# Two transformer blocks in one kernel: feed-forward turns of both tiles together, latent attention in head pairs

### Which function is being tuned?

```python
# feed-forward of either block (x: 256 x 1024)
h = h + (silu(u @ ffn_w_gate) * (u @ ffn_w_up)) @ ffn_w_down

# block 2, one product cut into its parts
c_q, c_kv, k_rope, g_q, g_k, g_v, g_lr, g_og, gate_a, gate_b = split(u @ w_in)
q = (rmsnorm(c_q) @ w_uq).reshape(S, 8, 96)        # 64 plain + 32 rotated columns
q_rope = apply_rope(q[..., 64:])
kv = (rmsnorm(c_kv) @ w_ukv).reshape(S, 8, 128)    # k_nope, v
k = concat(k_nope, apply_rope(k_rope) for all heads)
p = softmax(where(causal, q @ k.T * 96 ** -0.5, -inf))
y_a = (p @ v) @ w_o
log_a = log_sigmoid(g_lr @ w_gate2 + b_gate) / 16  # decay of GLA
mix = sigmoid(gate_a) * y_a + sigmoid(gate_b) * (gla(...) @ gla_w_o)
```

### Which lines change?

In both feed-forward layers, both tiles of a piece are turned in one visit, after the first strip of tile 1 of the next product. In the first block, the two turns of q_b share a slot, and the turn of the differential heads moves two slots forward, into slots that already hold a visit. In the second block, the first product (`latent`) takes its eight strips per tile as six and two in place of five and three; the turns of the gate's low-rank part join those of the latent, and the first q/k turn of GLA joins the decay sums. The rotation of q, and the copy of the rotated k to all heads, become a DVE step of their own, `rotate`, two slots and one slot before the last of `gate_a2`; GLA's last steps move one slot back. The latent attention goes two items at a time. For the first tile's two pairs (128 keys) both items share one `aux` bank, one copy and one semaphore wait. Shares come first in a slot on every engine. Near the end of `gla_v_og`, ACT skips the weight splitting that it would do behind the last two strips, and DVE that behind the last.

```diff
     def ffn(up, down, tag, nxt):
         run(f"{up}0", [4, 4], {(0, 1): [do("stats", tag, 0)], (0, 2): [do("norm_turn", tag, 1)],
-                               (1, 0): [do("stats", tag, 1)], (1, 7): [do("ffn_turn", f"{up}0", 0)]})
-        for j in range(1, 5):
-            after = {(1, 0): [do("ffn_turn", f"{up}{j - 1}", 1)], (1, 7): [do("ffn_turn", f"{up}{j}", 0)]}
-            run(f"{up}{j}", [4, 4], after)
-        run(f"{up}5", [4, 4], {(0, 3): [do("ffn_turn", f"{up}4", 1)], (1, 7): [do("ffn_turn", f"{up}5", 0)]})
-        after = {(1, 1): [do("ffn_turn", f"{up}5", 1)]}
+                               (1, 0): [do("stats", tag, 1)]})
+        for j in range(1, 6):
+            run(f"{up}{j}", [4, 4], {(1, 0): [do("ffn_turn", f"{up}{j - 1}", t) for t in range(TOKS)]})
+        after = {(1, 0): [do("ffn_turn", f"{up}5", t) for t in range(TOKS)]}
...
-    q[0].append(do("q_b_turn", 0))
-    q[1].append(do("q_b_turn", 1))
+    q[0] += [do("q_b_turn", 0), do("q_b_turn", 1)]
...
-            q[20 + i // 4].append(do("turn_y", "da", i // 4))
+            q[18 + i // 4].append(do("turn_y", "da", i // 4))
...
-    FIRST_OF = ("q_b_turn", "k_b_turn", "pv", "da_out", "heads_out", "turn_p", "combine", "share", "pair", "score",
+    FIRST_OF = ("share", "q_b_turn", "k_b_turn", "pv", "da_out", "heads_out", "turn_p", "combine", "pair", "score",
                 "da_norm", "da_heads", "turn_y")
...
-    run("latent", [5, 3], {(0, 1): [do("stats", "mix2", 0)], (0, 3): [do("norm_turn", "mix2", 1)],
-                           (1, 1): [do("stats", "mix2", 1)], (1, 6): [do("gate_lr_turn", 0)]})
-    run("gla_qk", [4, 4], {(0, 0): [do("latent_turn", 0)], (0, 2): [do("gate_lr_turn", 1)],
-                           (1, 0): [do("latent_turn", 1)], (1, 2): [do("decay_logits")],
-                           (1, 7): [do("decay_sums")]})
+    run("latent", [6, 2], {(0, 1): [do("stats", "mix2", 0)], (0, 3): [do("norm_turn", "mix2", 1)],
+                           (1, 1): [do("stats", "mix2", 1)]})
+    run("gla_qk", [4, 4], {(0, 0): [do("gate_lr_turn", 0), do("latent_turn", 0)],
+                           (1, 0): [do("gate_lr_turn", 1), do("latent_turn", 1)], (1, 2): [do("decay_logits")],
+                           (1, 7): [do("decay_sums"), do("gla_qk_turn", 0)]})
     g = [[] for _ in range(16)]
-    g[0] = [do("gla_qk_turn", 0), do("gla_decay", 0)]
+    g[0] = [do("gla_decay", 0)]
     g[1] = [do("gla_qk_turn", 1), do("gla_decay", 1)]
...
-    g[13] = [do("gla_output", 0)]
-    g[14] = [do("gla_output", 1)]
-    g[15] = [do("gla_heads", 0)]
+    g[13] = [do("rotate", 0)]
+    g[14] = [do("gla_output", 0), do("rotate", 1)]
+    g[15] = [do("gla_output", 1)]
     mm("gla_v_og", 4, g[0:8], 1, 2)
     run("uq", [3])
     run("ukv", [2])
     mm("gate_a2", 4, g[8:16], 1, 2)
     m = [[] for _ in range(16)]
-    m[0] = [do("mla_turn", 0), do("gla_heads", 1)]
-    m[1] = [do("mla_turn", 1)]
-    m[2] = [do("turn_y", "gla", 0)]
-    m[3] = [do("turn_y", "gla", 1)]
-    for i in range(8):
-        m[i + 2].append(do("score", "mla", i))
-        m[i + 3].append(do("share", "mla", i))
-        m[i + 4].append(do("turn_p", "mla", i))
-        m[i + 5] += [do("pv", "mla", i), do("heads_out", "mla", i)]
+    m[0] = [do("mla_turn", 0), do("gla_heads", 0)]
+    m[1] = [do("mla_turn", 1), do("gla_heads", 1)]
+    m[2] = [do("turn_y", "gla", 0), do("turn_y", "gla", 1)]
+    for k, (sc, sh, tp, pv) in enumerate(((2, 3, 4, 6), (4, 5, 6, 7), (6, 7, 8, 10), (8, 10, 12, 14))):
+        for i in (2 * k, 2 * k + 1):
+            m[sc].append(do("score", "mla", i))
+            m[sh].append(do("share", "mla", i))
+            m[tp].append(do("turn_p", "mla", i))
+            m[pv] += [do("pv", "mla", i), do("heads_out", "mla", i)]
...
+        def paired(kind, i):
+
+            return kind == "mla" and i < 4
+
+        def first_col(kind, i, hb):
+
+            return 256 * (i % 2) + 128 * hb if paired(kind, i) else 256 * hb
...
+                elif kind == "turn_p" and paired(a[0], a[1]):
+                    kind, i = a
+                    if i % 2 == 0:
+                        marks["turned_out", ("p", kind, i)] = counts["turned_out"] + 1
+                        return
+                    act.wait_ge(*at("turned", ("p", kind, i)))
+                    if i >= 2:
+                        act.wait_ge(*at("pv_done", (kind, i - 2)))
+                    nc.scalar.activation(
+                        probs_T[kind].rearrange("p i (h n) -> p i h n", h=2)[:, :, :, 0:P],
+                        aux[bank_of[kind, i]].rearrange("p (i h n) -> p i h n", i=2, h=2), ACT.Copy)\
+                        .then_inc(*tick("turned_out", ("p", kind, i)))
...
+                    if st[1:3] == ("gla_v_og", TOKS - 1) and st[3] >= KD - 2:
                         continue
...
+                if name != "uq":
+                    dve.wait_ge(*at("mm_done", (name, t)))
...
+                    wait_pair = paired(kind, i) and i % 2 == 0
+                    if wait_pair or not paired(kind, i):
+                        into(bank)
                     for hb in range(2):
-                        m = nc.tensor.matmul(aux[bank][:, hb * 256:hb * 256 + n], att_q(kind, hb, i),
+                        m = nc.tensor.matmul(scores(kind, i, hb), att_q(kind, hb, i),
                                              att_k(kind, hb, i), start=True, stop=True)
+                    if wait_pair:
+                        marks["scored", (kind, i)] = counts.get("scored", 0) + 1
+                        return
                     m.then_inc(*tick("scored", (kind, i)))
...
+                            d = P * (i % 2) if paired(kind, i) else 0
+                            m = nc.tensor.matmul(aux[bank][hb * HD:hb * HD + HD, d:d + P], v[:, kt, c:c + HD],
                                                  probs_T[kind][:, i % 2, hb * 256 + kt * P:hb * 256 + (kt + 1) * P],
                                                  start=(kt == 0), stop=(kt == kts - 1))
-                            if kt == kts - 1:
+                            if kt == kts - 1 and not (paired(kind, i) and i % 2 == 0):
...
+                elif kind == "rotate":
+                    t, = a
+                    dve.wait_ge(*at("acc_act", ("uq", t)))
+                    q = row[:, t, 0:768].rearrange("p (h d) -> p h d", h=MLA_H)[:, :, NOPE:MLA_QK]
+                    c = cos2[:, t, :, :].rearrange("p a b -> p (a b)").rearrange("p (o d) -> p o d", o=1)\
+                        .to_broadcast([P, MLA_H, ROPE])
+                    s = sin[:, t, :].rearrange("p (o d) -> p o d", o=1).to_broadcast([P, MLA_H, 16])
+                    A = rt[:, 0, :, :, :].rearrange("p h a d -> p h (a d)")
+                    B = rt[:, 1, :, :, :].rearrange("p h a d -> p h (a d)")
+                    then(nc.vector.tensor_tensor(A, q, c, ALU.mult))
+                    then(nc.vector.tensor_tensor(B[:, :, 0:16], q[:, :, 16:32], s, ALU.mult))
+                    then(nc.vector.tensor_tensor(B[:, :, 16:32], q[:, :, 0:16], s, ALU.mult))
+                    then(nc.vector.tensor_tensor(q[:, :, 0:16], A[:, :, 0:16], B[:, :, 0:16], ALU.subtract))
+                    signal(nc.vector.tensor_tensor(q[:, :, 16:32], A[:, :, 16:32], B[:, :, 16:32], ALU.add),
+                           "vec", ("q_rotated", t), True)
+                    k = klr[:, t, 0:ROPE].rearrange("p (o d) -> p o d", o=1)\
+                        .to_broadcast([P, MLA_H, ROPE])
+                    signal(nc.vector.tensor_copy(ktm[:, t, :, NOPE:MLA_QK], k), "vec", ("k_rotated", t))
...
+                    if st[1:4] == ("gla_v_og", TOKS - 1, KD - 1):
+                        continue
```

More of the change, by code:

```diff
@@ L544, in program @@
                 continue
+            elif kind == "score" and paired(*a) and a[1] % 2:
+                bank_of[tuple(a)] = bank_of["mla", a[1] - 1]
             elif kind in ("score", "turn_y", "q_b_turn", "k_b_turn", "gla_output"):
@@ L548, in program @@
                 bank_of[key] = b
-                busy_until[b] = last_use[key] if kind == "score" else i
+                busy_until[b] = last_use["mla", a[1] | 1 if paired(*a) else a[1]] if kind == "score" else i
         def scores(kind, i, hb):
             if kind == "mla":
-                return aux[bank_of[kind, i]][:, hb * 256:hb * 256 + att_keys(kind, i)]
+                c = first_col(kind, i, hb)
+                return aux[bank_of[kind, i]][:, c:c + att_keys(kind, i)]
             return aux[bank_of[kind, i - i % 2 + hb]][:, i % 2 * 256:i % 2 * 256 + SEQ]
@@ L857, in step @@
                     qt, n = divmod(i, 4)
+                    if paired(kind, i):
+                        if i % 2 == 0:
+                            marks["turned_high", ("heads", kind, i)] = counts["turned_high"] + 1
+                            return
+                        act.wait_ge(*at("pv_done", (kind, i)))
+                        nc.scalar.activation(yT[0][:, n - 1:n + 1, qt * P:(qt + 1) * P],
```

(53 more changed lines are left out.)

### What did one profiled run look like?

The page is one execution under the profiler, slowest core; times in us unless marked ns, Lnnn a source line. Parts: engine busy times, 40 slices in busy tenths (PEclk is TensorE's granted clock), DMA queues, the critical chain, the costliest instruction groups (busy, mean ns, idle before and its releaser), DMA issues.

```text
span 760.5 us, 10179 instructions
## 1 busy us (share of the span) xinstructions
PE 751.5 (99%) x3847; PEld 618.9 (81%) x3847; DVE 481.9 (63%) x744; ACT 402.9 (53%) x610; POOL 55.1 (7%) x129
## 2 busy tenths in 40 slices
PE   9999999999999999999999999999999999999997
PEld 7887877888888888888898887877888888888886
DVE  5586767566855655765386886566765565656643
ACT  5646766544653535544378555667355454444522
POOL 1100100000460000000032000200002000000000
PEclk9999999999999999999999999999999999999999
DMA  8856363555755655645575463452554655655641
GB/s 313 267 193 218 116 191 116 191 177 165 229 168 185 213 163 177 219 153 181 154 247 156 134 214 112 118 164 85 188 185 162 206 177 174 203 188 155 211 139 56
DMA packets 57199, 134.32 MB, mean 177 GB/s; under 512 B 7815, under 2 KB 13246, under 8 KB 57150
## 3 DMA queue, kind: packets, MB, share of 16 engines
q1 hardware_dynamic: 56496, 132.14, 53.6%
q10 hardware_dynamic: 654, 1.53, 0.6%
HBM read 132.60 MB, written 1.05 MB: 176 GB/s over the span
## 4 chain that ended last, share of the span: by engine, by line
PE 90%; DVE 4%; ACT 3%; issue 2%; POOL 0%; ACTq 0%; DVEq 0%; POOLq 0%
PE acc L1077 80%; PE aux L1002 4%; PE aux L1142 1%; ACT weights_high L669 1%; PE aux L1173 1%; ACT probs L824 1%; PE acc L1068 1%; DVE probs L1652 1%; PE aux L1275 1%; DVE probs L1615 1%; PE aux L1195 0%; PE aux L991 0%; PE aux L1204 0%; DVE gates L1438 0%; DVE weights_low L1362 0%
## 5 line engine op out<-in xcount | busy, mean ns | idle before, releaser
L1077 PE MATMUL acc<-weights_high,h_high 128*128 128x512 f32 (+1 forms) x720 | 231.7, 397 | 1.0 <-ACT k_latent L748 0.8
L1362 DVE SCALAR_TENSOR_TENSOR weights_low<-weights_raw,gain_columns,weights_high 128x1024 fp32r<-128x1024 f32 (+3 forms) x189 | 218.4, 1190 | 13.9 <-ACT weights_high L669 13.7
L1077 PE MATMUL acc<-weights_high,h_low 128*128 128x512 f32 (+1 forms) x720 | 224.5, 388 | 0.0
L1077 PE MATMUL acc<-weights_low,h_high 128*128 128x512 f32 (+1 forms) x720 | 223.9, 387 | 0.0
L669 ACT ACTIVATE weights_high<-weights_raw,gain_columns 128x1024 fp32r<-128x1024 f32 (+3 forms) x188 | 195.4, 1075 | 20.6 <-DMA weights_raw<-in_w_in_dram 8.9
L1077 PEld LDWEIGHTS acc<-weights_low,h_high 128*128 128x128 f32 x720 | 134.4, 188 | 28.0
L1077 PEld LDWEIGHTS acc<-weights_high,h_low 128*128 128x128 f32 x720 | 134.2, 188 | 27.8 <-DVE h_low L1381 0.4
L1077 PEld LDWEIGHTS acc<-weights_high,h_high 128*128 128x128 f32 x720 | 129.6, 188 | 28.5 <-issue 4.7
L1359 DVE TENSOR_TENSOR weights_low<-weights_raw,weights_high 128x1024 fp32r<-128x1024 f32 x68 | 81.0, 1220 | 35.6 <-ACT weights_high L669 35.5
L669 ACT ACTIVATE weights_high<-weights_raw 128x1024 fp32r<-128x1024 f32 x68 | 69.7, 1057 | 49.6 <-DMA weights_raw<-in_ffn_w_down_dram 21.3
L1851 POOL TENSOR_SCALAR stats<-stats 128x1 f32<-128x1 f32 (+1 forms) x15 | 7.7, 511 | 614.5 <-ACT row L682 285.5
(11 more groups left out here) (267 smaller groups left out, 678.1 us busy)
## 6 DMA issues: line engine op xcount, KB each, us to landing
weights_raw<-in_w_in_dram SPq DMA_DIRECT2D x59, 512.0 KB, 5.2
weights_raw<-in_w_gate_dram SPq DMA_DIRECT2D x44, 256.0 KB, 3.3
weights_raw<-in_w_up_dram SPq DMA_DIRECT2D x44, 256.0 KB, 4.1
weights_raw<-in_w_down_dram SPq DMA_DIRECT2D x22, 512.0 KB, 4.7
weights_raw<-in_ffn_w_gate_dram SPq DMA_DIRECT2D x44, 256.0 KB, 3.4
weights_raw<-in_ffn_w_up_dram SPq DMA_DIRECT2D x44, 256.0 KB, 4.2
weights_raw<-in_ffn_w_down_dram SPq DMA_DIRECT2D x22, 512.0 KB, 4.9
weights_raw<-in_w_out_dram SPq DMA_DIRECT2D x16, 512.0 KB, 4.6
```

What stands on the lines that cost most here:

```text
L1077: i = nc.tensor.matmul(acc[:, 2 * t + b, 0:width], lhs[:, k0, sl], w[:, u % RING, base + d:base + d + width], start=(kt == 0 and n == 0), ...
L1362: i = nc.vector.scalar_tensor_tensor(lo[:, u % RING, c], raw[:, u % RING, c], gcol[:, g:g + 1], hi[:, u % RING, c].bitcast(F32), ALU.mult, ...
```

### How fast was the old version?

| | before |
|---|---|
| device time, median of three runs | 762.38 us |
| profiled execution's own time | 762.25 us |
| its span in the profile | 760.5 us |
| TensorE (PE) busy | 751.5 us, 99% |
| DVE busy | 481.9 us, 63% |
| ACT busy | 402.9 us, 53% |
| chain that ended last, by engine | PE 90%, DVE 4%, ACT 3%, issue 2% |
| granted TensorE clock, mean share of full speed | 0.998 |

### What was expected?

TensorE, 99% busy, was taken as the bound. Merged feed-forward pairs -0.5, nine further visits -0.45, waits -0.6 and a new wait +0.4 summed to about -1.2 us, so 761.2 us, range 758.9 to 762.6.

### Faster or slower?

Run time went down by 0.87%.

The kernel takes 755.93 us (median of four runs, 755.73 to 756.01) where the kernel before takes 762.42 us beside it: 6.5 us less, ratio 0.9913 with a 95% interval of 0.9901 to 0.9924. The prediction was 761.2 us, in a range of 758.9 to 762.6.

A forecast was written before the change was run, and what follows sets the result against it.

The forecast's parts named there:

- TensorE bounds the kernel: Where the change acts, TensorE is busy 99% of the span, so only what takes its time or makes it wait counts.
- A merged pair of feed-forward visits gives back 0.04 us: Feed-forward layers: two small visits cost 0.97 us, one double visit 0.93; twelve merged pairs give 0.5 us.
- Waits give back 0.6 us: TensorE's idle times for k_latent's copy (0.8 us) and a probs_T copy (0.4 us) shrink, 0.6 us less in the sum.
- Half of the 0.8 us ahead of gate_a2 goes: Wait for k_latent's copy: fewer weight splits ahead and the rotation moved from between two evictions remove perhaps half of 0.8 us.
- A new wait of 0.4 us at the third head pair: Latent attention, two 256-key heads: scores, exponentials and shares bunched into about three products before the turn, 0.4 us allowed.
- About 0.45 us for nine further visits: Gate-rank and q/k turns, q_b, differential heads and latent attention lose about nine visits, estimated at 0.3 to 0.6 us together.
- The strongest way to the other side: Bunched pair's shares queue behind DVE weight splits; TensorE waits at two turns, some 2 us, giving 763 us; slower had chance 0.12.

The follow-up runs named there:

- the rotation and its neighbours alone: Kernel before with q's rotation as its own step, GLA's output steps one slot later and weight splits behind gla_v_og's last strips skipped: 760.64 us against 762.57.

### Why was the prediction wrong?

The kernel went from 762.42 to 755.93 us, 6.5 us less, where 761.2 us, 1.2 us less, was forecast. **Main cause:** TensorE lost waits, by a new order of steps on DVE and ACT, far more than it lost visits. With shares first in their slot, the rotation moved out of the eviction and a few steps shifted, and no visit taken away, the kernel took 758.60 us against 762.59: 4.0 of the 6.5 us. Most of the other 2.5 us lies in the two feed-forward layers and in the product gla_o beside the latent attention, some 1.2 us each by the start times of the products, and part of that is waits again.

- *TensorE bounds the kernel: right.* It ran the same 3847 matmuls in both, and the other engines worked as long as before.
- *A merged pair of feed-forward visits gives back 0.04 us, since transposes cost their own time: right.* The feed-forward pieces with one double visit in place of two small ones took 0.04 to 0.07 us less each. With the feed-forward part alone the kernel took 761.20 us against 762.57. That is more than the 0.5 us that the sum has for the twelve pairs: by the stages the two layers lost 1.1 us, and about half of it is a wait of 0.3 us per layer at the visit behind the last piece's fourth strip. There, before, DVE made tile 0's low copy ahead of emptying tile 1's accumulator; merged, the emptying comes first. This half is read from the traces; moving that visit alone, unmerged, changed nothing (762.59 against 762.59 us), so its position was not the cause.
- *Waits give back 0.6 us: the term that failed.* It was built on two waits of the profile's list (0.8 us for a copy named k_latent, 0.4 us for one of the turned probabilities). Half of the first is 0.4 us; the prediction does not say where the other 0.2 us come from. It passed over a wait of 0.3 us that the list has at GLA's first output step, and put at nothing every wait that the list lacks. Both listed waits, and that third one, are gone from the list of the kernel after. The time from one product's start to the next shows more: 0.4 to 0.5 us at each of two visits of the neighbourhood attention, of which the list had nothing. DVE's shares stood there behind a copy that waited for ACT, 1.35 us idle. Shares first in the slot, and nothing else, took 762.57 to 760.90 us, and the 0.4 us for the turned probabilities is not in that kernel's list. The Trainium skill states in "PSUM — Partial Sum Buffer", section "Engine vs sequencer instructions", that the queues of ScalarE and VectorE are strictly first in, first out; the trace agrees, by that idle time with the shares' input ready.
- *Half of the 0.8 us ahead of gate_a2 goes: mis-sized.* All of it went, 0.9 us from start to start, with 0.4 us ahead of it in uq and 0.8 us behind it in gate_a2, for which the sum had nothing: the rotation and its neighbours alone took the kernel from 762.57 to 760.64 us. The copy that the list names was not the one that was late. It was DVE's copy of v out of the first tile's accumulator, which ended 0.1 us before TensorE went on, behind five rotation operations and a weight split.
- *A new wait of 0.4 us at the third head pair: right in kind, but it hangs on the order.* With the pairs alone, the shares at their old place, TensorE sat idle 0.77 us there and the kernel took 762.10 us against 762.57. In the kernel after, with shares first, that turn follows the product ahead of it without a wait. The forecast had no term for the order of the shares.
- *About 0.45 us for nine further visits: shown in part only.* Three of them went with the pairs alone, 0.5 us and not clear of no difference, of which the runs cannot say how much was the visits and how much waits. The other six were not taken away by themselves.
- *No term at all* had the six and two strips of the latent product. There a wait of about 0.4 us went from the trace, and a new one of 0.4 us came: by the trace, the second tile's gate turn now waits for the first tile's low copy. This was not tried by itself.
- *The strongest way to the other side*, waits of 2 us at the pairs, did not come.

### What carries over to other kernels?

Where TensorE looks 99% busy, don't take its idle time for its waits: compare the start-to-start times of like visits, and ask of each long one which copy it needed. Look then at the order on the engine that makes this copy: a short operation whose input is ready, put ahead of one that waits for another engine, was worth more here (1.7 us) than twelve visits taken away (1.4 us). And an eviction that the next product needs goes ahead of copies that have time.

### What did the runs show of the hardware beyond what was expected?

A wait can hide in TensorE's busy time. Two 512-column matmuls are recorded as 0.62 us but follow each other every 0.45 us, so a wait of up to 0.17 us leaves no idle time. The Trainium skill says in "Perfetto Trace Analysis", section "Tensor Engine Instruction (MATMUL, LD_WEIGHTS)", that the profiler estimates a matmul's end from its size; the trace agrees: a 512-column matmul is recorded as 0.39 us though the next one starts after 0.23 us, and 4.3 us of busy time went with no matmul less. The idle time of the weight load (0.40 us in a visit of the neighbourhood attention, where the matmul itself had none) shows the wait better.

Small products with v have a price of entry that transposes don't show. Timeline of TensorE in the kernel after:

```profile
509.19 0.61 PE L1108 MATMUL acc<-weights_low,h_high 128*128 128x512 f32 x2
509.74 0.66 PE L1246 MATMUL aux<-probs_T,v_latent 128*64 128x128 f32 x8
510.32 0.74 PE L1108 MATMUL acc<-weights_high,y_high 128*128 128x512 f32 x2
...
516.75 0.61 PE L1108 MATMUL acc<-weights_low,y_high 128*128 128x512 f32 x2
517.29 1.09 PE L1246 MATMUL aux<-probs_T,v_latent 128*64 128x128 f32 x16
518.31 0.73 PE L1108 MATMUL acc<-weights_high,y_high 128*128 128x512 f32 x2
```

The trace holds two matmuls for each such product of the program. Eight recorded ones cost 510.32 - 509.19 - 0.45 = 0.68 us and sixteen 518.31 - 516.75 - 0.45 = 1.11 us, so 0.054 us each and about 0.25 us for the visit. The other visits of sixteen in this trace cost the same 1.11 to 1.12 us, which speaks against a hidden wait. Four transposes cost 0.36 us and eight 0.79: next to nothing beside their own time.
